# The last token tile's routing table stays in SBUF for the down stage

## The chip, the core and the metric

The kernel runs on one core of a Trainium2 chip (trn2). The metric is the device time of one execution in microseconds (us); lower is better. The engines are TensorE (PE, with its weight loads as PEld), VectorE (DVE), ScalarE (ACT), GpSimd (POOL) and SyncE (SP). Each runs its own instructions in order and waits for the others on semaphores. Transfers go over three DMA queues that share the core's 16 DMA engines: SyncE's, ScalarE's and GpSimd's.

## The reference, cut to what matters

The program is two transformer blocks over 512 tokens of width 1024, in float32. All that comes before the last layer is the same in both kernels. The last layer looks up experts for each token (128 x 128 = 16384 experts, 8 heads, 16 picks a head, so 128 picks a token):

```python
def chunk(xc):                      # 128 tokens at a time
    q = einsum('td,dhk->thk', xc, w_query) ...
    s = einsum('thpk,hpnk->thpn', q, sub_keys)
    top_s, top_i = top_k(s, 16)
    cand_i = top_i[..., 0, :, None] * 128 + top_i[..., 1, None, :]
    best_s, best_pos = top_k(cand_s, 16)
    idx = take_along_axis(cand_i, best_pos)      # 128 experts for each token
    g = softmax(best_s)
    u = take(expert_u, idx);  v = take(expert_v, idx)
    act = gelu(einsum('td,thkd->thk', xc, u))
    return einsum('thk,thkd->td', g * act, v)
x = x + peer_ffn(...)
```

## The kernel before, in words

The 512 tokens are four tiles of 128. Tile 0 is done by picks: GpSimd gathers, for each of its 128 picks, one row of `expert_u` per token into `ring` (four slots of 128x1024, line 556), VectorE takes the dot with `h_row` (line 1613), and later the same with rows of `expert_v`, added into `y` (line 1735). Tiles 1 to 3 (384 tokens, `TD`) are done densely. In the up stage TensorE computes for each of 128 columns m the 128 experts of this column times all 384 tokens (`row_group`, lines 1765 to 1767), ScalarE takes the gelu into `act_out` (line 938) and stores it to DRAM, `expert_acts[m]` (line 930, `store_acts`). In the down stage, for each m, the activations are multiplied by a routing table that is zero where an expert isn't picked, and TensorE multiplies the product with `expert_v` (`out_rows`, lines 2183 to 2185, 18 matmuls a group).

The routing table of one token tile is `spread`, 128 x 128 x 128 float32, 64 KB in each partition, at 100 to 164 KB. It is made for tiles j = 0, 1, 2 one after the other while the up stage runs: in 16 columns a tile, `rows` (VectorE, one-hot rows), `weigh` (ScalarE), `sums` (TensorE, line 2142) and `take_rows` (ScalarE, line 967). After each, in a gap of columns (`GAPS`: 8, 8 and 16), the table is written to DRAM, `expert_weights[j]`, in eight pieces of 1 MB (line 994), since the next tile needs `spread` again. After the third, the place holds the tiles of the down stage: `we` at 100 KB, `x_back` (x, kept in DRAM since before the up stage and loaded back) at 116 and `y` at 132. So `x_back` is loaded once half of the third table is stored (line 998), and the down stage waits for the rest of it (`spilled_late`).

What sets the order is written out by hand. Every group of expert rows comes as `raw` (512 KB, SyncE's queue, four slots); ScalarE makes the high part `whi` (`hi`, line 575), VectorE the low part `wlo` (`lo`, line 1601), three groups ahead of TensorE. In the last gap VectorE does, for each column, one `low()` and then two or three dots (`dot`), each of which waits for its gather. In the last four columns a step of the down stage follows (`out_step`): on ScalarE `load_column` (lines 1013 and 1014: the table's column for three tiles into `g_ring`, the activations into `act_in`), on VectorE the product into `we32` (line 1723), on ScalarE its high part (line 1025), on VectorE its low part (line 1727). `out_step(3)` and later ones on ScalarE come behind the landing of the last column's store. TensorE does groups 0 to 3 of the down stage, then waits for `x_landed` and turns x into the banks (`turn_x`, line 2165), then does the other 124 groups.

Of the kernel before, what the change touches and what calls it, by code (L numbers as in the profile page):

```python
# [30 lines left out]
F32 = mybir.dt.float32  # L31
F32R = mybir.dt.float32r
# [6 lines left out]
P = 128  # L39
# [110 lines left out]
def build(nc, stream, ada, c_rows, smalls, consts, smalls2, consts2, keys, u_rows, xin, out):  # L150
# [149 lines left out]

    g_ring = place("g_ring", 177, [P, 4, TD], F32)
    act_out = place("act_out", 164, [P, 4, TD], F32)
    act_in = place("act_in", 183, [P, 4, TD], F32)
    we32 = place("we32", 189, [P, 2, TD], F32)

    we = place("we", 100, [P, WSLOTS, 2, TD], F32R)
    x_back = place("x_back", 116, [P, KT, T], F32)
    y = place("y", 132, [P, TT, D], F32)


    expert_weights = nc.dram_tensor("expert_weights", (DT, P, NK, P), F32).ap()

# [122 lines left out]
    spilled = sem("spilled")  # L435
    spilled_late = sem("spilled_late")
    acts_stored = [sem(f"acts_stored{s}") for s in range(4)]
# [54 lines left out]
    with nc.Block() as block:  # L492
# [73 lines left out]
        def _(act):  # L566
# [408 lines left out]
            for j in range(DT):  # L975
                if j:
                    act.wait_ge(spilled, 16 * PIECES * j)
                weigh(CHUNKS * j)
                for k in range(CHUNKS):
                    c = CHUNKS * j + k  # L980
                    hi(up + CHUNK_AT[j] + k + LOOK)
                    if k:
                        take_rows(c - 1)
                    if k + 1 < CHUNKS:
                        weigh(c + 1)
                    column(CHUNK_AT[j] + k, None, False)
                take_rows(CHUNKS * j + CHUNKS - 1)
                act.wait_ge(spread_ready, 2 * CHUNKS * (j + 1))
                for k in range(GAPS[j] - 4 * (j == DT - 1)):
                    pieces = (k,) if j == DT - 1 else (2 * k, 2 * k + 1)  # L990
                    for p in pieces:
                        if p < PIECES:
                            rows = slice(PIECE * p, PIECE * p + PIECE)
                            act.dma_start(expert_weights[j][:, rows, :], spread[:, rows, :]).then_inc(  # L994
                                spilled if j < DT - 1 or p < PIECES // 2 else spilled_late, 16)
                    if j == DT - 1 and k == PIECES:
                        act.wait_ge(spilled, 16 * PIECES * (DT - 1) + 16 * PIECES // 2)
                        act.dma_start(x_back[:, :, :], x_kept).then_inc(x_landed, 16)
                    column(CHUNK_AT[j] + CHUNKS + k, None)
# [3 lines left out]
            def load_column(m, i):  # L1003
# [6 lines left out]
                else:  # L1010
                    g = expert_weights[:, :, bass.ds(i * 4 + m, 1), :].rearrange("a n m t -> n a (m t)")
                    a = expert_acts[bass.ds(i * 4 + m, 1)].rearrange("a n t -> (a n) t")
                act.dma_start(g_ring[:, s, :].rearrange("p (a t) -> p a t", a=DT), g).then_inc(g_landed[s], 16)
                act.dma_start(act_in[:, s, :], a).then_inc(a_landed[s], 16)

            def out_step(m, i=None):

                if m >= AHEAD:
                    hi(down + m, i, 4)
                if m + 3 < NK:  # L1020
                    load_column(m + 3, i)
                act.wait_ge(we_mul, at(m + 1, i, 4))
                if m >= WSLOTS:
                    act.wait_ge(pe_groups, at(down + m - WSLOTS + 1, i, 4))
                act.activation(we[:, m % WSLOTS, 0, :], we32[:, m % 2, :], ACT.Copy).then_inc(we_hi_ready, 1)

# [4 lines left out]
            for k in range(4):  # L1031
                column(NK - 4 + k, None)
                if k:
                    out_step(k - 1)
            store_acts(NK - 1, None)
            act.wait_ge(ring_used, PICKS)
            act.activation(gel[:, :], dots[:, :], ACT.Gelu_apprx_tanh).then_inc(gel_ready, 1)
            act.wait_ge(spilled_late, 16 * PIECES // 2)
            for k in range(4):
# [17 lines left out]
        def _(dve):  # L1057
# [659 lines left out]
            def out_step(m):  # L1717
# [3 lines left out]
                if m >= 2:  # L1721
                    dve.wait_ge(we_ready, m - 1)
                dve.tensor_tensor(we32[:, m % 2, :], act_in[:, m % 4, :], g_ring[:, m % 4, :], ALU.mult).then_inc(we_mul, 1)
                if m >= AHEAD:
                    low()
                dve.wait_ge(we_hi_ready, m + 1)
                dve.tensor_tensor(we[:, m % WSLOTS, 1, :], we32[:, m % 2, :], we[:, m % WSLOTS, 0, :].bitcast(F32),  # L1727
                                  ALU.subtract).then_inc(we_ready, 1)

            def add_row(n=1):  # L1730
# [6 lines left out]
                cursor[1] += n  # L1737

            for k in range(4):
                low()  # L1740
# [21 lines left out]
        def _(pe):  # L1762
# [407 lines left out]
            def out_rows(m, i=None):  # L2170
# [5 lines left out]
                for tt in range(1, TT):  # L2176
# [3 lines left out]
                    for half in range(2):  # L2180
                        rh, rl = (w[:, c % R, 4 * half:4 * half + 4, :].rearrange("p b n -> p (b n)") for w in (whi, wlo))
                        bank = psum[2 * tt + half][:, :]
                        pe.matmul(bank, we[:, m % WSLOTS, 0, toks], rh, start=m == 0, stop=False, skip_group_check=True)  # L2183
                        pe.matmul(bank, we[:, m % WSLOTS, 1, toks], rh, start=False, stop=False, skip_group_check=True)  # L2184
                        mm = pe.matmul(bank, we[:, m % WSLOTS, 0, toks], rl, start=False, stop=last, skip_group_check=True)  # L2185
                    if last:
# [104 lines left out]
```

## Time and profile before

| | |
|---|---|
| time, median of 3 runs | 3367.31 us (3367.08 to 3372.91) |
| the profiled execution, its own time | 3378.14 us |
| its span in the trace | 3376.3 us |
| TensorE busy | 3223.0 us, 95% |
| VectorE, ScalarE, GpSimd busy | 60%, 39%, 41% |
| HBM read and written | 580.69 MB, 54.53 MB |

The span is what the trace covers of one execution. A busy share is over the whole span; what a change in one stage is worth has to be read from that stage. "PEclk" is the clock that TensorE was granted, as a share of full speed (2.4 GHz; the other level is 1.2 GHz, 0.5). A row with `<-` names what an engine waited for.

### The profile page before, as it was taken

The page shows a single profiled execution, that of the slowest core. Times are in us where ns is not written, and L with a number is a line of the kernel's source. Part 1 is how long each engine was busy: PE and PEld are TensorE (multiplying, and loading weights), DVE is VectorE, ACT ScalarE, POOL GpSimd, SP SyncE. Part 2 cuts the span into 40 slices and gives each one's busy share as a digit, 9 for nine tenths or more (in the row PEclk, how much of TensorE's full clock was granted, in tenths as well). Part 3 has the DMA queues.
Part 4 walks back from the last instruction along what each step waited for, and adds up shares of the span by engine and source line. Part 5 has one row for each costly group of instructions (what it writes and reads, how often), then busy time and mean ns, then how long its engine had stood idle before and what let it go on. Part 6 is the DMA issues. An engine that isn't in the chain of part 4 may idle for free. (4 is left out here: it accounts for less than half of the span.)

```text
span 3376.3 us, 44805 instructions
## 1 busy us (share of the span) xinstructions
PE 3223.0 (95%) x15268; PEld 2753.7 (82%) x15268; DVE 2039.0 (60%) x2980; ACT 1319.1 (39%) x2029; POOL 1371.8 (41%) x686
## 2 busy tenths in 40 slices
PE   6999889999999999999998899999989897999999
PEld 4888668888888888888876677999989896888887
DVE  5562386613653164411157668987957766888887
ACT  3222243323332233322244653244857652333333
POOL 3444335444544444444443224466423343222221
PEclk8999989999999999999999889999999998999999
DMA  6554325532654222222322003355888899999997
GB/s 251 195 189 144 106 88 205 195 110 81 216 191 145 95 89 99 94 93 95 106 81 75 25 32 113 102 172 172 293 322 306 291 349 363 342 361 361 366 358 273
DMA packets 237531, 636.91 MB, mean 189 GB/s; under 512 B 22880, under 2 KB 105056, under 8 KB 233824
## 3 DMA queue, kind: packets, MB, share of 16 engines
q1 hardware_dynamic: 89440, 324.78, 27.5%
q10 hardware_dynamic: 111104, 176.30, 14.8%
q0 software_dynamic: 36864, 134.23, 11.2%
q8 instruction: 72, 1.18, 0.1%
q14 instruction: 51, 0.42, 0.0%
HBM read 580.69 MB, written 54.53 MB: 188 GB/s over the span
## 5 line engine op out<-in xcount | busy, mean ns | idle before, releaser
L532 POOL TENSOR_TENSOR wlo<-raw,whi 128x1024 fp32r<-128x1024 f32 x394 | 1022.4, 2598 | 1233.3 <-ACT whi L575 1232.7
L1765 PE MATMUL bank<-hhi,whi 128*128 128x512 f32 (+1 forms) x2688 | 1005.8, 374 | 51.4 <-DVE hlo L1328 22.1
L1766 PE MATMUL bank<-hlo,whi 128*128 128x512 f32 (+1 forms) x2688 | 997.2, 371 | 0.0
L1767 PE MATMUL bank<-hhi,wlo 128*128 128x512 f32 (+1 forms) x2688 | 996.6, 371 | 0.0
L575 ACT ACTIVATE whi<-raw 128x1024 fp32r<-128x1024 f32 x599 | 631.9, 1058 | 911.2 <-PE bank L1767 532.9
L1765 PEld LDWEIGHTS bank<-hhi,whi 128*128 128x128 f32 x2688 | 510.0, 190 | 123.8 <-issue 23.9
L1767 PEld LDWEIGHTS bank<-hhi,wlo 128*128 128x128 f32 x2688 | 509.4, 190 | 66.8
L1766 PEld LDWEIGHTS bank<-hlo,whi 128*128 128x128 f32 x2688 | 510.0, 190 | 66.1 <-issue 0.7
L1064 DVE CUSTOM_DVE_ANT_0 ada_raw<-ada_raw,cond_row 128x1024 f32<-128x1024 f32 x128 | 307.3, 2432 | 156.9 <-DMA ada_raw<-ada_dram 156.8
L1601 DVE TENSOR_TENSOR wlo<-raw,whi 128x1024 fp32r<-128x1024 f32 x205 | 250.7, 1223 | 161.8 <-ACT whi L575 140.2
L2183 PE MATMUL bank<-whi,we 128*128 128x512 f32 x768 | 300.4, 391 | 9.4 <-DVE we L1727 6.1
L556 POOL DMA_INDIRECT ring<-u_rows_dram,cell_u x128 | 179.2, 1400 | 298.0 <-DVE dots L1613 278.7
L2184 PE MATMUL bank<-whi,we 128*128 128x512 f32 x768 | 299.9, 390 | 0.0
L2185 PE MATMUL bank<-wlo,we 128*128 128x512 f32 x768 | 299.7, 390 | 0.0
L556 POOL DMA_INDIRECT ring<-stream_dram,cell_v x128 | 140.9, 1101 | 365.1 <-DVE y L1735 354.9
L1765 PE MATMUL bank<-uhi,whi 128*128 (+1 forms) x704 | 273.9, 389 | 0.0
L1766 PE MATMUL bank<-ulo,whi 128*128 (+1 forms) x704 | 273.9, 389 | 0.0
L1767 PE MATMUL bank<-uhi,wlo 128*128 (+1 forms) x704 | 273.9, 389 | 0.0
L644 ACT ACTIVATE uhi<-u 128x512 f32 (+1 forms) x88 | 55.6, 632 | 421.7 <-DVE u L1207 419.1
L1207 DVE TENSOR_TENSOR u<-silu,bank 128x512 f32<-128x512 f32 x85 | 58.2, 685 | 260.1 <-PE bank L1767 215.6
L2183 PEld LDWEIGHTS bank<-whi,we 128*128 128x128 f32 x768 | 144.8, 189 | 40.7 <-issue 4.9
L1613 DVE CUSTOM_DVE_ANT_0 ring<-ring,h_row 128x1024 f32<-128x1024 f32 x128 | 153.2, 1220 | 36.8 <-DMA ring<-u_rows_dram,cell_u 36.6
(326 smaller groups left out, 4063.6 us busy)
## 6 DMA issues: line engine op xcount, KB each, us to landing
raw<-stream_dram SPq DMA_DIRECT2D x599, 512.0 KB
ada_raw<-ada_dram ACTq DMA_DIRECT2D x128, 512.0 KB, 4.1
expert_acts<-act_out ACTq DMA_DIRECT2D x128, 192.0 KB
expert_weights<-spread ACTq DMA_DIRECT2D x24, 1024.0 KB
g_ring<-expert_weights ACTq DMA_DIRECT2D x128, 192.0 KB
act_in<-expert_acts ACTq DMA_DIRECT2D x128, 192.0 KB
first_raw<-ada_dram SPq DMA_DIRECT2D x8, 1024.0 KB, 18.1
x<-xin_dram ACTq DMA_DIRECT2D x1, 2048.0 KB, 7.1
```

Source lines behind the costliest of these rows:

```text
L532: pool.tensor_tensor(wlo[:, s, :, :], raw[:, s, :, :], whi[:, s, :, :].bitcast(F32), ALU.subtract).then_inc(lo_ready, 1)
L556: pool.indirect_dma_start(ring[:, q % RING, :], None, rows, bass.IndirectOffsetOnAxis(ap=cell[:, c:c + 1], axis=0)).then_inc(ring_landed[q ...
L575: act.activation(whi[:, s, :, :], raw[:, s, :, :], ACT.Copy).then_inc(hi_ready, 1)
L1064: dve.tensor_tensor_reduce(ada_raw[:, u % 2, :], ada_raw[:, u % 2, :], cond_row[:, :], 1.0, 0.0, ALU.mult, ALU.add, ada_dot[:, u % KT:u % ...
L1601: dve.tensor_tensor(wlo[:, s, :, :], raw[:, s, :, :], whi[:, s, :, :].bitcast(F32), ALU.subtract).then_inc(lo_ready, 1)
L1613: dve.tensor_tensor_reduce(ring[:, q % RING, :], ring[:, q % RING, :], h_row[:, :], 1.0, 0.0, ALU.mult, ALU.add, dots[:, q:q + 1]).then_in ...
L1765: pe.matmul(bank, whi[:, s, b, :], rhi, start=start, stop=False)
L1766: pe.matmul(bank, whi[:, s, b, :], rlo, start=False, stop=False)
L1767: return pe.matmul(bank, wlo[:, s, b, :], rhi, start=False, stop=stop)
L2183: pe.matmul(bank, we[:, m % WSLOTS, 0, toks], rh, start=m == 0, stop=False, skip_group_check=True)
L2184: pe.matmul(bank, we[:, m % WSLOTS, 1, toks], rh, start=False, stop=False, skip_group_check=True)
L2185: mm = pe.matmul(bank, we[:, m % WSLOTS, 0, toks], rl, start=False, stop=last, skip_group_check=True)
```

## The change

The third table (j = 2) isn't written to DRAM. It stays in `spread` through the down stage. `expert_weights` has two tiles, `g_ring` and its loads hold 256 tokens of a column, and the product on VectorE becomes two instructions: 256 tokens from `g_ring`, 128 from `spread`. The tiles of the down stage move to other places: the four slots of `we` become single tiles at 190, 193, 196 and 172 KB, `x_back` goes to 64 KB and `y` to 80 KB, where `hhi` and `hlo` are, which the last up column still reads. So the load of `x_back` moves behind the last column, right ahead of its store on ScalarE's queue. The waits for `spilled` (in the last gap) and `spilled_late` go; VectorE gets a wait for the whole table before its first `out_step`.

```diff
-    g_ring = place("g_ring", 177, [P, 4, TD], F32)
+    g_ring = place("g_ring", 177, [P, 4, TD - P], F32)
-    act_in = place("act_in", 183, [P, 4, TD], F32)
-    we32 = place("we32", 189, [P, 2, TD], F32)
-    we = place("we", 100, [P, WSLOTS, 2, TD], F32R)
-    x_back = place("x_back", 116, [P, KT, T], F32)
-    y = place("y", 132, [P, TT, D], F32)
-    expert_weights = nc.dram_tensor("expert_weights", (DT, P, NK, P), F32).ap()
+    act_in = place("act_in", 181, [P, 4, TD], F32)
+    we32 = place("we32", 187, [P, 2, TD], F32)
+    we = [place(f"we{s}", at_kb, [P, 2, TD], F32R) for s, at_kb in enumerate((190, 193, 196, 172))]
+    x_back = place("x_back", 64, [P, KT, T], F32)
+    y = place("y", 80, [P, TT, D], F32)
+    expert_weights = nc.dram_tensor("expert_weights", (DT - 1, P, NK, P), F32).ap()
...
                 for k in range(GAPS[j] - 4 * (j == DT - 1)):
-                    pieces = (k,) if j == DT - 1 else (2 * k, 2 * k + 1)
-                    for p in pieces:
-                        if p < PIECES:
+                    for p in (2 * k, 2 * k + 1):
+                        if j < DT - 1 and p < PIECES:
                             rows = slice(PIECE * p, PIECE * p + PIECE)
-                            act.dma_start(expert_weights[j][:, rows, :], spread[:, rows, :]).then_inc(
-                                spilled if j < DT - 1 or p < PIECES // 2 else spilled_late, 16)
-                    if j == DT - 1 and k == PIECES:
-                        act.wait_ge(spilled, 16 * PIECES * (DT - 1) + 16 * PIECES // 2)
-                        act.dma_start(x_back[:, :, :], x_kept).then_inc(x_landed, 16)
+                            act.dma_start(expert_weights[j][:, rows, :], spread[:, rows, :]).then_inc(spilled, 16)
                     column(CHUNK_AT[j] + CHUNKS + k, None)
...
-                act.dma_start(g_ring[:, s, :].rearrange("p (a t) -> p a t", a=DT), g).then_inc(g_landed[s], 16)
+                act.dma_start(g_ring[:, s, :].rearrange("p (a t) -> p a t", a=DT - 1), g).then_inc(g_landed[s], 16)
...
                 if k:
                     out_step(k - 1)
+            act.dma_start(x_back[:, :, :], x_kept).then_inc(x_landed, 16)
             store_acts(NK - 1, None)
             act.wait_ge(ring_used, PICKS)
             act.activation(gel[:, :], dots[:, :], ACT.Gelu_apprx_tanh).then_inc(gel_ready, 1)
-            act.wait_ge(spilled_late, 16 * PIECES // 2)
...
-                dve.tensor_tensor(we32[:, m % 2, :], act_in[:, m % 4, :], g_ring[:, m % 4, :], ALU.mult).then_inc(we_mul, 1)
+                dve.tensor_tensor(we32[:, m % 2, 0:TD - P], act_in[:, m % 4, 0:TD - P], g_ring[:, m % 4, :], ALU.mult)
+                dve.tensor_tensor(we32[:, m % 2, TD - P:TD], act_in[:, m % 4, TD - P:TD], spread[:, m, :], ALU.mult).then_inc(we_mul, 1)
...
+            dve.wait_ge(spread_ready, 2 * DT * CHUNKS)
             for k in range(4):
                 low()
                 dot(2 + (k == 3))
```

On ScalarE, in the last gap of the up stage, this stands before (the last of `spread`, then three columns; `act_out` is the gelu, `expert_acts<-act_out` its store):

```order
L967 ACTIVATE spread<-bank 128x128x4 [waits hot_used]
L967 ACTIVATE spread<-bank 128x128x4
L994 DMA expert_weights<-spread 128x2048 [waits spread_ready]
L575 ACTIVATE whi<-raw 128x1024 [waits pe_groups,raw_landed2]
L938 ACTIVATE act_out<-bank 128x384 [waits acts_stored0,pe_groups]
L930 DMA expert_acts<-act_out 128x384 [waits gelu_done]
L994 DMA expert_weights<-spread 128x2048
L575 ACTIVATE whi<-raw 128x1024 [waits pe_groups,raw_landed3]
L938 ACTIVATE act_out<-bank 128x384 [waits acts_stored1,pe_groups]
L930 DMA expert_acts<-act_out 128x384 [waits gelu_done]
```

and this after:

```order
L966 ACTIVATE spread<-bank 128x128x4 [waits hot_used]
L966 ACTIVATE spread<-bank 128x128x4
L574 ACTIVATE whi<-raw 128x1024 [waits pe_groups,raw_landed2,spread_ready]
L937 ACTIVATE act_out<-bank 128x384 [waits acts_stored0,pe_groups]
L929 DMA expert_acts<-act_out 128x384 [waits gelu_done]
L574 ACTIVATE whi<-raw 128x1024 [waits pe_groups,raw_landed3]
L937 ACTIVATE act_out<-bank 128x384 [waits acts_stored1,pe_groups]
L929 DMA expert_acts<-act_out 128x384 [waits gelu_done]
```

The eight stores are gone from between the columns, and so is the load of `x_back` that stood behind the eighth. On ScalarE, at the end of the up stage (the last step of the down stage that comes ahead of the last store, and the first behind it), before:

```order
L1025 ACTIVATE we<-we_182 128x384 [waits we_mul]
L930 DMA expert_acts<-act_out 128x384 [waits gelu_done]
L1037 ACTIVATE gel<-dots 128x128 [waits ring_used]
L575 ACTIVATE whi<-raw 128x1024 [waits acts_stored3,acts_stored2,raw_landed2,acts_stored1,pe_groups,acts_stored0,spilled_late]
L1013 DMA g_ring<-expert_weights 128x3x128 [waits we_mul]
```

and after:

```order
L1019 ACTIVATE we_185<-we_182 128x384 [waits we_mul]
L1029 DMA x_back<-x_kept 128x4096
L929 DMA expert_acts<-act_out 128x384 [waits gelu_done]
L1032 ACTIVATE gel<-dots 128x128 [waits ring_used]
L574 ACTIVATE whi<-raw 128x1024 [waits acts_stored3,raw_landed2,acts_stored2,pe_groups,acts_stored1,acts_stored0]
L1007 DMA g_ring<-expert_weights 128x2x128 [waits we_mul]
```

The load of `x_back` now stands directly ahead of the last store, for whose landing the next high part waits. On VectorE, a step of the down stage (`we_182` is `we32`), before:

```order
L1723 TENSOR_TENSOR we_182<-act_in,g_ring 128x384 [waits a_landed0,g_landed0]
L1727 TENSOR_TENSOR we<-we_182,we 128x384 [waits we_hi_ready]
L1601 TENSOR_TENSOR wlo<-raw,whi 128x1024 [waits hi_ready]
L1613 ISA ring,dots<-ring,h_row 128x1024 [waits ring_landed3]
L1613 ISA dots 128x1
```

and after:

```order
L1717 TENSOR_TENSOR we_182<-act_in,g_ring 128x256 [waits a_landed0,g_landed0]
L1718 TENSOR_TENSOR we_182<-act_in,spread 128x128
L1722 TENSOR_TENSOR we_183<-we_182,we_183 128x384 [waits we_hi_ready]
L1595 TENSOR_TENSOR wlo<-raw,whi 128x1024 [waits hi_ready]
L1607 ISA ring,dots<-ring,h_row 128x1024 [waits ring_landed3]
L1607 ISA dots 128x1
```

The product is two instructions instead of one; the rest of the step stands as it did.

## Rows read from the trace of the kernel before

**Rows 1.** The page, busy time of each engine.

```profile
PE 3223.0 (95%) x15268; PEld 2753.7 (82%) x15268; DVE 2039.0 (60%) x2980; ACT 1319.1 (39%) x2029; POOL 1371.8 (41%) x686
```

**Rows 2.** Busy time by stretch; columns as the first row names them.

```profile
core 0: us, PE busy (x) PEld busy (x) DVE busy (x) ACT busy (x) POOL busy (x), PEclk, DMA share, GB/s
2660.00:2740.00 80.00, 80.00 (x543) 80.00 (x542) 70.55 (x86) 64.55 (x153) 33.21 (x24) 1.00 0.86 283
...
2780.20:2796.00 15.80, 10.48 (x49) 9.82 (x48) 8.44 (x12) 3.19 (x5) 5.97 (x5) 0.89 1.03 424
2796.00:2801.00 5.00, 0.00 (x0) 0.00 (x0) 2.36 (x3) 1.26 (x2) 0.20 (x1) 0.54 0.99 419
2801.00:2820.50 19.50, 19.43 (x96) 19.20 (x96) 12.88 (x19) 3.77 (x6) 9.73 (x8) 0.85 1.04 399
...
2834.60:2855.10 20.50, 15.67 (x54) 11.98 (x55) 12.70 (x21) 5.66 (x10) 6.98 (x5) 0.77 0.90 313
...
2866.60:3372.30 505.70, 505.70 (x2233) 418.58 (x2231) 413.70 (x489) 191.41 (x242) 135.62 (x124) 1.00 0.95 342
2744.60:2832.80 88.20, 68.50 (x354) 66.26 (x352) 51.11 (x74) 19.90 (x26) 37.99 (x30) 0.90 1.02 406
...
2846.10:2852.20 6.10, 6.10 (x28) 5.05 (x28) 1.10 (x2) 0.75 (x3) 1.22 (x2) 1.00 0.91 334
```

**Rows 3.** ScalarE in order of time: start, duration, line, operation, idle before.

```profile
2743.50 0.49 ACT L938 ACTIVATE act_out<-bank 128x384 f32<-128x384 f32 x1 [1.54 <-PE bank L1767]
...
2764.30 0.49 ACT L938 ACTIVATE act_out<-bank 128x384 f32<-128x384 f32 x1 [2.12 <-PE bank L1767]
```

**Rows 4.** VectorE's waits, 2739 to 2867: us in total, times, longest.

```profile
DVE ring L1613 <- DMA ring<-u_rows_dram,cell_u: 36.6, 24, 3.6
```

**Rows 5.** The chain of waits, 2739 to 2867: shares, then start, us, what.

```profile
by line: DMA ring<-u_rows_dram,cell_u 61.6%; DVE ring L1613 8.5%; issue 6.2%; PE bank L2165 5.6%; DMA expert_acts<-act_out 4.5%; DVE wlo L1601 2.9%; ACT whi L575 2.4%; PE bank L2183 1.4%; POOL ring L556 1.3%; PE bank L2184 1.2%; PE bank L21
...
2740.89 1.07 ACT whi L575
...
2785.53 13.09 DMA ring<-u_rows_dram,cell_u
2798.64 1.23 DVE ring L1613
...
2832.87 0.48 DVE we L1723
...
2846.10 5.81 DMA expert_acts<-act_out
...
2859.46 7.14 PE bank L2165 x64
```

**Rows 6.** Gathers of `u_rows`, two stretches: count, ns, first and last start.

```profile
L556 POOL DMA_INDIRECT ring<-u_rows_dram,cell_u x27: 936/945/1682, 2744.6 to 2823.3; - x27
L556 POOL DMA_INDIRECT ring<-u_rows_dram,cell_u x14: 936/941/1938, 2801.7 to 2833.1; - x14
```

**Rows 7.** TensorE in order of time, at two starts.

```profile
2801.07 0.69 PE L1765 MATMUL bank<-hhi,whi 128*128 128x384 f32 x1 [7.25 <-DVE wlo L1601]
...
2855.10 0.47 PE L2183 MATMUL bank<-whi,we 128*128 128x512 f32 x1 [1.54 <-DVE we L1727]
```

**Rows 8.** DMA issues: queue, count, KB each, median us to landing.

```profile
expert_weights<-spread ACTq DMA_DIRECT2D x24, 1024.0 KB
g_ring<-expert_weights ACTq DMA_DIRECT2D x128, 192.0 KB
...
x_kept<-x ACTq DMA_DIRECT2D x1, 2048.0 KB, 6.3
...
x_back<-x_kept ACTq DMA_DIRECT2D x1, 2048.0 KB, 27.0
```

**Rows 9.** Two products on VectorE: count, ns min/median/max, first and last start.

```profile
L1723 DVE TENSOR_TENSOR we<-act_in,g_ring x128: 543/551/559, 2832.8 to 3356.1; 128x384 f32<-128x384 f32 x128
L1747 DVE TENSOR_TENSOR act_w<-gel,gain x1: 282/282/282, 2854.9 to 2854.9; 128x128 f32<-128x128 f32 x1
```

More of the change, by code:

```diff
@@ L435, in build @@
     spilled = sem("spilled")
-    spilled_late = sem("spilled_late")
     acts_stored = [sem(f"acts_stored{s}") for s in range(4)]
@@ L1024, in out_step @@
                     act.wait_ge(pe_groups, at(down + m - WSLOTS + 1, i, 4))
-                act.activation(we[:, m % WSLOTS, 0, :], we32[:, m % 2, :], ACT.Copy).then_inc(we_hi_ready, 1)
+                act.activation(we[m % WSLOTS][:, 0, :], we32[:, m % 2, :], ACT.Copy).then_inc(we_hi_ready, 1)
             for k in range(4):
@@ L1726, in out_step @@
                 dve.wait_ge(we_hi_ready, m + 1)
-                dve.tensor_tensor(we[:, m % WSLOTS, 1, :], we32[:, m % 2, :], we[:, m % WSLOTS, 0, :].bitcast(F32),
+                dve.tensor_tensor(we[m % WSLOTS][:, 1, :], we32[:, m % 2, :], we[m % WSLOTS][:, 0, :].bitcast(F32),
                                   ALU.subtract).then_inc(we_ready, 1)
@@ L2182, in out_rows @@
                         bank = psum[2 * tt + half][:, :]
-                        pe.matmul(bank, we[:, m % WSLOTS, 0, toks], rh, start=m == 0, stop=False, skip_group_check=True)
-                        pe.matmul(bank, we[:, m % WSLOTS, 1, toks], rh, start=False, stop=False, skip_group_check=True)
-                        mm = pe.matmul(bank, we[:, m % WSLOTS, 0, toks], rl, start=False, stop=last, skip_group_check=True)
+                        pe.matmul(bank, we[m % WSLOTS][:, 0, toks], rh, start=m == 0, stop=False, skip_group_check=True)
+                        pe.matmul(bank, we[m % WSLOTS][:, 1, toks], rh, start=False, stop=False, skip_group_check=True)
+                        mm = pe.matmul(bank, we[m % WSLOTS][:, 0, toks], rl, start=False, stop=last, skip_group_check=True)
                     if last:
```

## The prediction

> **What bounds the kernel now.** I read the busy table and the engines' times by stretch first. TensorE is busy 95% of the span [rows 1]. In the down stage, from 2866.6 us on, it is busy 505.70 of 505.70 us at full granted clock [rows 2]: what DMA carries there (342 GB/s) holds nobody up. So moving fewer bytes in that stage alone buys nothing. The other place where the third table costs something is its spill, between the last `sums` at about 2739 us and the steady down stage at 2866.6. There TensorE is busy 10.48 of 15.80 us, 0.00 of 5.00, 19.43 of 19.50 and 15.67 of 20.50, in all four stretches at a granted clock of 0.54 to 0.89, while DMA moves 399 to 424 GB/s with a busy share of 0.99 to 1.04 until 2820.5 [rows 2].
>
> How much is to be had: the first gap columns end at 2743.50 and, five columns on, 2764.30 [rows 3], so a column costs 4.16 us when nothing is missing. The sixteenth would end at 2743.50 + 15 x 4.16 = 2805.9. The four first down groups cost 4.08 us each (505.70 us over 124 groups) and the turning of x 7.14 us [rows 5], which gives 2829.4 with no wait at all. The turning ends at 2866.6. So 37 us are lost in this transition, and that is the ceiling.
>
> Who is waited for: the chain of waits in this stretch gives 61.6% to the gathers of `u_rows` into `ring`, one of them landing 13.09 us after its issue [rows 5]. VectorE stands 24 times before a dot for such a gather, 36.6 us in all [rows 4]; behind the dot in VectorE's order stands the low part `wlo` of the next group, and TensorE waits for that. From 2744.6 to 2823.3 there are 27 gathers, 78.7/26 = 3.03 us apart. In the stretch behind the spill (2801.7 to 2833.1, 14 gathers) they are 31.4/13 = 2.42 us apart [rows 6].
>
> **The change part by part.**
>
> *The eight stores of the third table go* (1024 KB each, [rows 8]): 8.4 MB, of which the first is issued just ahead of the high part at 2740.89 [rows 5] and is mostly done by 2744.6; I take 7.4 MB as left then. *x_back moves* out of this stretch too: 2.1 MB. *The first four loads of `g_ring`* shrink by a third of 192 KB, 0.3 MB together. From 2744.6 until VectorE makes the first product of the down stage at 2832.8, DMA carries 406 GB/s for 88.2 us = 35.8 MB [rows 2]. Left are 35.8 - 7.4 - 2.1 - 0.3 = 26.0 MB, at the same 406 GB/s 64.0 us: the first product comes at 2808.6, 24.2 us earlier (2832.8 is the L1723 piece of [rows 5]). The gathers would be 3.03 - 24.2/26 = 2.10 us apart. Bounds: if they stay 2.42 us apart as behind the spill (there DMA is at 1.04 with no store of the table left), the gain is 26 x 0.61 = 15.9 us. At the other end TensorE sets the pace: the low part of the first down group needs the high part, which needs gap column 13 done, at 2743.50 + 12 x 4.16 = 2793.4; with 1.07 for the high part and 1.23 each for the low part and two dots ([rows 5]; a dot and a low part take the same) the product is at 2798.2, a gain of 34.6 us. I take 24.2, by the bytes, since the rate of DMA hardly moves between these stretches (399 to 424 GB/s). The waits for `spilled_late` and `spilled` and some 0.5 us of issue per store on ScalarE's queue go as well; they ended no wait that the chain shows, and I count nothing.
>
> Is TensorE kept fed until its last column? At 2.25 gathers a column VectorE would need 4.7 us a column against 4.16, and starts with three groups of low parts in hand (12.5 us); over the twelve steps that matter it falls back by 12 x 0.57 = 6.8 us. So columns 7 to 16 no longer wait, and the last one ends near 2806. TensorE then waits some 4 us for the low part of the first product, as it does for later parts today.
>
> *From the first product to the store of the last column* nothing changes in what stands on the engines: 2832.87 to 2846.10 in [rows 5], 13.2 us. The store is issued at 2822.
>
> *x_back is now issued right ahead of that store, on the same queue*, and ScalarE takes no high part of group 3 before the store has landed (`acts_stored`). In the profile this wait is the 5.81 us piece of the chain, and TensorE starts group 3 3.2 us behind it, at 2855.10 [rows 5, 7]. Behind x_back it is longer. Bounds: the same 2048 KB took 6.3 us in a quiet stretch and 27.0 us where it was issued at 2775.2 amid everything [rows 8]; so the wait becomes 6.3 to 27 us. In flight at that point are x_back 2.1, the store 0.2, column 5's two loads 0.3, some 1 MB of the four first gathers of v and one `raw` 0.5: 4.1 MB, and the stretch of 2846.1 to 2852.2 carried 334 GB/s [rows 2], which makes 12 us if all must be through; the store need not wait for all, and I take 11. That is +5.2 us. Queued behind ScalarE's wait are the high parts of groups 3 to 7, behind them VectorE's low parts, and behind those TensorE's group 3 and the turning.
>
> By a rule of the Trainium skill the reload would be cheaper: "DMA: Bandwidth & Descriptors", Anatomy of one DMA, puts a transfer at about 2.0 us and its bytes over 436 GB/s, 6.8 us for this one (an estimate from that page); the quiet row, 6.3, is near it. The same page, in Queues, rings and completion order, has each DMA engine take turns between the queues that have work, and with that the 27.0 us row agrees. By the first alone, with the store half a us behind it, the sum below would be 3.7 us better.
>
> *Clock.* TensorE is through group 2 at 2853.6 (2855.10 less the 1.54 us that it idled, [rows 7]), 7.5 us after the store's issue; group 3 would now start 11 + 3.2 us after that issue, so it would stand for about 6.7 us. After the idle stretch of 7.25 us that ended at 2801.07 the first matmul took 0.69 us, and the granted clock of 2796 to 2801 is 0.54, of 2801 to 2820.5 0.85 [rows 2, 7]: 0.15 x 19.5 = 2.9 us lost. I add 2.8.
>
> *The product in two instructions* (256 columns from `g_ring`, 128 from `spread`): 0.551 us for 384 columns and 0.282 for 128 [rows 9] give (0.551 - 0.282)/256 = 1.05 ns a column and 0.417 for 256, so +0.15 us a group on VectorE. Its busy time there is 413.70 us over 124 groups = 3.34 of 4.08 us [rows 2]; what hides the 0.15 is the 0.74 left, and beyond it that high and low parts are made three groups ahead of TensorE. Cost 0. Without this cover it is 119 x 0.15 = 18 us. *The smaller `g_ring` loads in the steady stage, the single `we` tiles and other addresses*: 0, hidden by TensorE's 100%.
>
> **Sum.** -24.2 + 5.2 + 2.8 = -16.2 us. The profiled execution has a span of 3376.3 and took 3378.14 us: 3361.9. The median of the runs shown is 3367.31, 10.8 below it, and none of my terms depends on that: 3351.
>
> **Rivals.**
>
> A, *the room of the spill isn't won and the moved reload eats of it.* The gathers stay 2.42 us apart (15.9 us won), the store lands 13 us behind x_back (+7.2), the clock +2.8: -5.9, at 3361.4. For it: in rows 6 that pace holds although the spill is over, DMA at 1.04. Against: until 2834.6 x_back's tail, backlog of `raw` and the first loads were in that traffic too.
>
> B, *TensorE's columns alone set the pace*, and x_back lands as in the quiet row (+1.5, no clock loss): -34.6 + 1.5 = -33, at 3334. For it: in 2660 to 2740 TensorE never waits with gathers at 283 GB/s [rows 2]. Against: the gap has 2.25 gathers in 4.16 us where that stretch has 1.75 in 5.94.
>
> C, *x_back is as slow as it was*, 27.0 us [rows 8]: +21.2 + 2.8 against -24.2, -0.2 us: no change, 3367. Against: most of the traffic that slowed it is over by then.
>
> D, slower: *VectorE becomes the bound of the down stage.* The split product costs more than rows 9 allow, for instance because the second instruction reads `spread` where other traffic goes. It decides from 0.74 us a group on; at 1.0 us extra, the 119 groups give 0.26 x 119 = 31 us, less 16: +15, 3382. Against: 0.15 by the rows, and nothing like it in them. The Trainium skill speaks for the direction: "VectorE: DVE Perf Modes", The TRN2 errata, has every instruction with SBUF sources pay a fixed latency of about 151 cycles at 0.96 GHz, 0.157 us here (an estimate by the page). The two rows agree with it, and it stays under 0.74.
>
> That the change doesn't do what it says is no rival: in the order of instructions the eight stores are gone and every load of `g_ring` is a third smaller.
>
> **How the numbers follow.** The forecast (-10 to -25) 0.60, A 0.14, B 0.13, C 0.06, D 0.05, something else 0.02. What a measurement can tell from no change is 0.2%, 6.7 us. The forecast and B are beyond it, A half: faster 0.60 + 0.13 + 0.07 = 0.80; same 0.07 + 0.06 = 0.13; slower 0.07. The range takes in A and most of B: 3337 to 3364; the forecast's own is 3342 to 3357.
>
> **What would show it.** Gathers of the gap about 2.1 us apart, landing in 6 to 7 us; no idle TensorE before the end of the last up column near 2806; the first product near 2809; the last column's store landing about 11 us after its issue, with TensorE idle some 7 us before group 3 at lower clock behind it; the down stage again at 4.08 us a group with VectorE 0.15 us a group busier. Wrong it would be if the store's wait is over 20 us, if the gathers stay at 2.4 us or more, or if TensorE idles behind 2860.

## The result: 0.23% faster, half of what was forecast

| | before | changed |
|---|---|---|
| median of 13 runs on one chip | 3372.91 us (3367.08 to 3377.35) | 3365.10 us (3360.14 to 3370.45) |
| ratio of the times | 1 | 0.9977, 95% interval 0.9969 to 0.9985 |
| the profiled execution, its own time | 3378.14 us | 3363.04 us |
| its span | 3376.3 us | 3361.2 us |

The change wins 7.8 us in the medians, where 16 were forecast. The two profiled executions lie 15.1 us apart, but not all of that belongs to the change. I measure from the start of the last activation that writes the third `spread` (t0: 2739.83 us before, 2733.78 changed). From there to the start of the last matmul of the turning of x it is 126.5 us before and 117.5 changed: 9.0 us won. From that matmul to the end it is 510.0 us in both. The other 6 us lie ahead of t0, where both kernels do the same work; what they are stands under hardware below.

Busy time by stretch of the changed kernel (from, to, length; busy us and number of instructions of TensorE, its weight loads, VectorE, ScalarE, GpSimd; granted clock, DMA share, GB/s):

```profile
2738.80:2808.90 70.10, 63.49 (x352) 62.21 (x351) 50.11 (x74) 18.66 (x26) 39.20 (x30) 0.97 1.00 370
2808.90:2822.10 13.20, 8.13 (x19) 5.96 (x20) 10.83 (x20) 4.09 (x7) 6.24 (x5) 0.51 0.96 346
2822.10:2835.15 13.05, 8.18 (x37) 6.43 (x35) 1.10 (x3) 0.44 (x2) 1.23 (x2) 1.00 0.80 299
2835.15:2851.60 16.45, 13.52 (x84) 12.24 (x85) 11.18 (x21) 8.56 (x12) 0.00 (x0) 0.79 0.78 260
2851.60:3356.00 504.40, 504.40 (x2227) 417.66 (x2226) 420.89 (x607) 190.75 (x241) 143.46 (x124) 1.00 0.92 327
```

The last row answers to the down stage in [rows 2]: TensorE is busy all the time in both, VectorE does 420.89 us instead of 413.70 in about the same length, and DMA moves 327 GB/s instead of 342. Nobody there gains or loses. The first row answers to 2744.6 to 2832.8 of before: the same work of the last gap in 70.1 us instead of 88.2, but at 370 GB/s and not at 406.

The chain of waits of the changed kernel, from the last `spread` to the turning (start, us, what; "..." marks pieces left out):

```profile
by line: DMA ring<-u_rows_dram,cell_u 39.9%; DVE ring L1607 11.1%; DMA expert_acts<-act_out 10.7%; issue 7.2%; PE bank L2161 6.0%; DVE wlo L1595 4.6%; ACT whi L574 3.4%; PE bank L2179 2.5%; PE bank L1763 2.3%; PE bank L1762 2.3%; PE bank L1
...
2745.78 7.94 DMA ring<-u_rows_dram,cell_u
...
2788.91 8.49 DMA ring<-u_rows_dram,cell_u
...
2808.76 0.34 DVE we L1717
2809.09 0.27 DVE we L1718
...
2822.08 12.84 DMA expert_acts<-act_out
2835.15 1.06 ACT whi L574
...
2844.38 7.14 PE bank L2161 x64
```

Against [rows 5]: the share of the gathers fell from 61.6% to 39.9%, a piece of them from 13.09 to some 8 us, and the store of the last column rose from 5.81 to 12.84 us. VectorE still waits 17 times for a gather, 19.4 us in all ([rows 4]: 24 times, 36.6):

```profile
DVE ring L1607 <- DMA ring<-u_rows_dram,cell_u: 19.4, 17, 2.4
```

TensorE's last column now ends 72 us behind t0, and its three longest idle times lie behind that (start, duration, and in brackets how long it stood and for what):

```profile
2810.64 0.76 PE L2179 MATMUL bank<-whi,we 128*128 128x512 f32 x1 [4.76 <-DVE we L1722]
...
2816.87 0.80 PE L2179 MATMUL bank<-whi,we 128*128 128x512 f32 x1 [3.33 <-ACT act_out L937]
...
2838.08 0.77 PE L2179 MATMUL bank<-whi,we 128*128 128x512 f32 x1 [7.80 <-DVE we L1722]
```

The first two stood in the kernel before as well (4.61 us at 2834.63, 3.26 at 2840.79); the third was 1.54 us [rows 7] and is what the moved load of x_back made of it.

### The profile page after: what moved, and what is told of

Same layout as the page of the kernel before. It is cut to its first block and busy times, and to the rows that moved or that the text cites. A ratio compares the mean times of both kernels' runs of the same rounds, so it can differ in the third digit from the quotient of the medians.

```text
span 3361.2 us, 44926 instructions
## 1 busy us (share of the span) xinstructions
PE 3213.1 (96%) x15268; PEld 2745.9 (82%) x15268; DVE 2046.6 (61%) x3108; ACT 1317.9 (39%) x2029; POOL 1378.5 (41%) x686
## 5 line engine op out<-in xcount | busy, mean ns | idle before, releaser
L2179 PE MATMUL bank<-whi,we 128*128 128x512 f32 x768 | 301.5, 393 | 15.9 <-DVE we L1722 12.6
L555 POOL DMA_INDIRECT ring<-stream_dram,cell_v x128 | 148.3, 1159 | 366.7 <-DVE y L1730 356.1
L2181 PEld LDWEIGHTS bank<-wlo,we 128*128 128x128 f32 x768 | 145.4, 189 | 30.6
## 6 DMA issues: line engine op xcount, KB each, us to landing
expert_weights<-spread ACTq DMA_DIRECT2D x16, 1024.0 KB, 13.9
```

The lines of the kernel that those rows point to most:

```text
L555: pool.indirect_dma_start(ring[:, q % RING, :], None, rows, bass.IndirectOffsetOnAxis(ap=cell[:, c:c + 1], axis=0)).then_inc(ring_landed[q ...
L2179: pe.matmul(bank, we[m % WSLOTS][:, 0, toks], rh, start=m == 0, stop=False, skip_group_check=True)
L2181: mm = pe.matmul(bank, we[m % WSLOTS][:, 0, toks], rl, start=False, stop=last, skip_group_check=True)
```

## The experiments

The two theories on the gap: **R**, the gathers of the last gap are paced by the round trip of a ring slot (issued, landed, dot, issued again); **B**, as the prediction had it, by the bytes that DMA must carry. A slot's round is all of that path, from one issue into a slot to the next into the same slot. On the end of the transition: **Q**, the last store is late because 2 MB stand ahead of it on its queue, and group 3 needs it. The kernels below ran in three series, each beside the kernel before on a chip of its own; "before" was at a median of 3375.12 us for the first four, 3371.24 for the next four and 3372.57 for the last. Places in time are read from each trace, in us behind t0; "distance" is that between issues of neighbouring gathers in the gap, and "turning ends" is the start of its last matmul. Since "before" differs by some us from one series to the next, and the changed kernel ran in none of the three, I compare kernels of different series by their ratios (0.1% is 3.4 us). Four or five runs give a ratio to within 0.15 to 0.2%, 5 to 7 us, so the gains of e2, e3, e5 and e6 over the changed kernel, 8 to 10 us each, can't be told from one another by their times; what each edit did is read from its trace. The expectations put the changed kernel's first product at 75.3 us; it is 74.9 counted from t0.

| | distance | first product | last store | group 3 | turning ends | median | ratio to before (95%) |
|---|---|---|---|---|---|---|---|
| before | 3.03 | 93.0 | 106.3 | 115.3 | 126.5 | 3372.91 | 1 |
| changed | 2.34 | 74.9 | 88.3 | 104.3 | 117.5 | 3365.10 | 0.9977 (0.9969 to 0.9985) |
| e1, three slots | 2.95 | 89.3 | 105.2 | 119.5 | 132.0 | 3378.36 | 1.0012 (1.0001 to 1.0022) |
| e2, a fifth slot | 2.28 | 68.7 | 82.1 | 98.1 | 110.9 | 3356.82 | 0.9951 (0.9931 to 0.9970) |
| e3, store ahead of x_back | 2.51 | 79.1 | 92.8 | 101.0 | 112.2 | 3357.45 | 0.9949 (0.9930 to 0.9968) |
| e4, stores back in | 2.96 | 90.9 | 104.3 | 120.0 | 133.9 | 3379.39 | 1.0014 (1.0003 to 1.0024) |
| e5, wait moved | 2.43 | 77.3 | 91.4 | 97.9 | 110.1 | 3357.73 | 0.9954 (0.9939 to 0.9969) |
| e6, even dots | 2.47 | 70.1 | 82.3 | 96.5 | 110.0 | 3355.45 | 0.9947 (0.9932 to 0.9962) |
| e7, e2 and e5 and early store | 2.23 | 67.5 | 75.7 | 89.4 | 100.5 | 3351.00 | 0.9936 (0.9921 to 0.9951) |
| e8, e7 and even dots | 2.17 | 61.7 | 70.5 | 83.2 | 94.3 | 3339.54 | 0.9907 (0.9891 to 0.9922) |
| e9, kernel before, a fifth slot | 3.10 | 90.0 | 103.5 | 111.9 | 123.1 | 3373.02 | 0.9996 (0.9986 to 1.0005) |

In e6 and e8 the gap begins with more dots done, so the 26 distances counted (gathers 96 to 122) start ahead of t0.

**e1: three ring slots.**

```diff
-RING = 4
+RING = 3
```

> The changed kernel with three ring slots for the gathered rows instead of four, nothing else. Theory R (the last gap is paced by the round trip of a slot: gather issued, landed, dot, issued again; with four slots 27 gathers are 2.34 us apart): with three slots they are 2.34 x 4/3 = 3.1 us apart, less what a shorter landing gives back, so 2.8 to 3.1; first product 12 to 20 us later than the 75.3 us behind the last spread of the changed kernel; time about +12 to +20 us. Rival B (the bytes on the DMA engines set the pace, as the prediction had it): the bytes are the same, so the gathers stay 2.3 to 2.4 us apart and the time does not change. Rival P (TensorE's 4.16 us a column): no change either.

The gathers went from 2.34 to 2.95 us apart, the first product came 14 us later, and the ratio rose by 0.35%, 12 us. The bytes are the same, so bytes alone don't set the pace, against theory B: with three slots it is the slots. Whether four slots leave room too is for e2 to show. Three slots x 2.95 = 8.8 us a round against four x 2.34 = 9.4: a slot's round even got shorter in the lighter traffic, as the lower end of the expectation allowed. The first 50 us from about t0, in the changed kernel, in the one with three slots, and in the kernel before (the three traces in this order; the last number is DMA's GB/s):

```profile
2733.60:2783.60 50.00, 50.00 (x290) 50.00 (x290) 36.66 (x52) 18.87 (x26) 27.51 (x20) 1.00 0.96 350
```
```profile
2739.20:2789.20 50.00, 46.06 (x263) 45.10 (x261) 29.91 (x42) 17.66 (x24) 21.05 (x17) 1.00 0.90 301
```
```profile
2739.80:2789.80 50.00, 43.98 (x240) 42.70 (x239) 27.50 (x38) 16.15 (x22) 19.66 (x15) 0.97 1.01 403
```

DMA carried 350, 301 and 403 GB/s. In e3 and e5, whose gap is that of the changed kernel, it carried 324 and 336, with distances of 2.51 and 2.43 us: four slots give 324 to 350, always below the 403 with the stores.

**e2: a fifth slot**, at 193 KB, which is free between the last `sums` and `out_step(1)`, for gathers 96 to 119. `SLOT` lists for each gather its slot, how often that was used before, and by which gather last.

```diff
+WIDE = (PICKS - 32, PICKS - 8)        # range(5) slots here, range(4) elsewhere
...
+    ring_more = place("ring_more", 193, [P, D], F32)
...
-                if q >= RING:
-                    pool.wait_ge(ring_used, q - RING + 1)
+                s, _, last = SLOT[q]
+                if last is not None:
+                    pool.wait_ge(ring_used, last + 1)
+                if s == 4 and last is None:
+                    pool.wait_ge(hot_used, DT * CHUNKS)
```

> The changed kernel with a fifth slot, at 193 KB, for the gathers 96 to 119 of the last gap alone. Theory R: 2.34 x 4/5 = 1.87 us apart where nothing else binds, and by the 26.0 MB at 406 GB/s not under 2.1, so 1.9 to 2.15; first product 5 to 8 us earlier than in the changed kernel, and the time 5 to 8 us less, if the last four columns don't bind. Rival B (bytes): still 2.3 to 2.4 us apart, landings longer in proportion (6.5 to over 8 us), no gain.

The first product came 6.2 us earlier than in the changed kernel's trace (8.4 earlier than the mean of the three traces with four slots: changed, e3, e5), and by the ratios the kernel is 9 us faster than the changed one. The distance is 2.28 us and not 1.9 to 2.15, though, so theory R alone missed: 4.6 us of the 6.2 is that gather 96 goes out 4.6 us earlier, the rest that they run a little closer. DMA moved 374 GB/s up to 2785 and 401 behind that, where the first loads of the down stage join:

```profile
2733.30:2785.00 51.70, 51.70 (x300) 51.70 (x299) 41.53 (x60) 19.13 (x26) 32.80 (x24) 1.00 1.00 374
2785.00:2802.00 17.00, 14.66 (x85) 14.34 (x83) 11.44 (x16) 2.88 (x4) 9.01 (x7) 1.00 1.04 401
```

So four slots had left room, and the fifth fills part of it. What binds with five is not shown: 374 GB/s is still below 403, and of a slot's round, 5 x 2.28 = 11.4 us, a gather's landing takes a median of 8.2, where in the changed kernel it took 7.7 of 9.4. The slot now stands longer between landing and next issue. TensorE has no idle time before its last column ends.

**e9: the same fifth slot in the kernel before.**

> The kernel before (eight stores of the third table, early x_back, everything as it was) with the fifth slot for gathers 96 to 119. Theory R+B (four slots bound the gap only where DMA has room; with the stores in it DMA is full, 403 GB/s and a share of 1.01 to 1.04): the gathers land later in proportion, 10.5 to 12 us instead of 9.0, and the first product comes 0 to 3 us earlier than the 93.0 us behind the last spread; time -3 to +1 us. Pure theory R (round trip whatever the traffic): the gap's gathers 3.03 x 4/5 = 2.4 us apart, first product 12 to 15 us earlier, time -12 us or better.

The ratio is 0.9996, no change that can be told; the distance 3.10 instead of 3.03, and 411 GB/s in the first 50 us:

```profile
2738.70:2788.70 50.00, 44.08 (x250) 42.81 (x249) 28.11 (x39) 15.83 (x21) 21.23 (x16) 1.00 1.02 411
```

With the stores in the gap, one more gather in flight makes each land later. A gather of this gap landed after a median of 13.9 us here, and after 10.5 in e4, which has the stores and four slots (first this run, then e4; min/median/max):

```profile
DMA to landing us min/median/max: 4.8/13.9/17.6
```
```profile
DMA to landing us min/median/max: 5.4/10.5/13.7
```

The slot is not worth quite nothing: gather 96 goes out 5.1 us earlier, the first product comes 3.0 us earlier, and among runs of like mean granted clock (0.976 and more, and below) the medians are 3368.9 against 3371.0 us and 3373.6 against 3376.3, 2 to 3 us less. Theory R wanted 12 us or more. So the two theories each hold in their place: before, the gap is bound by what DMA can carry, changed, mainly by its four slots. The step from one to the other is where the forecast went wrong. The same slot is worth 6 to 9 us in one kernel and at most 3 in the other.

**e4: the stores put back into the changed kernel**, to a place that nothing reads.

```diff
+    scratch = nc.dram_tensor("scratch", (P, NK, P), F32).ap()
...
+                        if j == DT - 1 and k < PIECES and p == 2 * k:
+                            rows = slice(PIECE * k, PIECE * k + PIECE)
+                            act.dma_start(scratch[:, rows, :], spread[:, rows, :]).then_inc(spilled, 16)
```

> The changed kernel, and the third table is also written to DRAM in the last gap, in the eight pieces of 1 MB as before, to a place that nothing reads; x_back stays behind the last column. This prices the stores alone. Theory R and the forecast both: 8.4 MB more on DMA; the first product comes at 85 to 93 us behind the last spread instead of 75.3, gathers 2.9 to 3.0 us apart, time +10 to +17 us, so slower than the kernel before, since the late x_back stays. If the early x_back was the larger part of what slowed the gathers before, the stores alone cost under 6 us.

The first product came 16 us later, and the ratio rose by 0.37%, 12 us. So the stores alone are nearly all that slowed the gap; the early load of x_back, still absent here, makes the 2 us of the 18 between the two kernels that are left, which is less than the gap varies by (4 us, see e3). And with stores and the late x_back together the kernel is slower than before: the moved load is the price of the change, and it is real.

**e3: the last store ahead of x_back.**

```diff
-            act.dma_start(x_back[:, :, :], x_kept).then_inc(x_landed, 16)
             store_acts(NK - 1, None)
+            act.dma_start(x_back[:, :, :], x_kept).then_inc(x_landed, 16)
```

> The changed kernel with the last column's store issued ahead of the load of x_back instead of behind it; two lines change places. Theory Q (the store lands late because 2 MB stand ahead of it on its queue, and TensorE's group 3 waits for it): the store lands in 5 to 7 us instead of 12.8, group 3 starts 9 to 10 us behind the issue instead of 15.9, and x_back lands 11 to 13 us behind its issue, about when group 3 ends; the turning starts at once or 1 us late; no half clock in group 3. Gain 6 to 9 us. Rival (the store is late because all queues are full then, wherever it stands): it lands in 10 to 13 us and nothing is gained.

The chain of this kernel at the store, and ScalarE in order of time:

```profile
2826.68 5.09 DMA expert_acts<-act_out
...
2832.01 1.07 ACT whi L574
```
```profile
2826.68 0.35 ACTq L929 DMA_DIRECT2D expert_acts<-act_out  x1
2827.07 0.45 ACTq L1030 DMA_DIRECT2D x_back<-x_kept  x1
```

The store landed in 5.09 us instead of 12.84, group 3 started 8.3 us behind its issue instead of 16.0, and the turning began 12.4 us behind it instead of 22.1. x_back landed in 10.9 us, hidden. So the stretch that the edit touches is 9.7 us shorter, and by the ratios the kernel is 9 us faster than the changed one, as theory Q says, by exchanging two lines. Up to the store this kernel is instruction for instruction the changed one, and its first product came at 79.1, not at 74.9: the gap itself varies by some 4 us from execution to execution.

**e5: the wait moved.** Columns 6 to 10, which `out_step(3)` to `out_step(7)` load, were stored long before.

```diff
-            for k in range(4):
-                act.wait_ge(acts_stored[k], 16 * NK // 4)
             for m in range(3, 8):
                 out_step(m)
+            for k in range(4):
+                act.wait_ge(acts_stored[k], 16 * NK // 4)
```

> The changed kernel; ScalarE's wait for the landing of all stores of activations stands behind out_step(7) instead of ahead of out_step(3) (the columns loaded until then, 6 to 10, were stored long before). The load of x_back stays ahead of the last store. Theory Q (the late group 3 is that wait alone): the high part of group 3 comes within 2 us of the store's issue instead of 13.1, group 3 follows group 2 with no idle TensorE, 11 to 12 us behind the store's issue less 4, and the turning, which needs x_back, starts 11.5 to 13 us behind the issue instead of 22.1: the same as with the two lines swapped (12.4). Gain on the changed kernel 8 to 10 us. Rival (TensorE or VectorE isn't ready either): group 3 stays 12 us or more behind the store's issue.

The chain of this kernel no longer has the store in it, but x_back itself:

```profile
2829.26 11.86 DMA x_back<-x_kept
2841.12 0.04 issue
2841.17 7.41 PE bank L2161 x64
```

The store itself, behind x_back, took 14.4 us to land here, and nobody waited for it. The high part of group 3 came 1.0 us behind the store's issue instead of 13.1, group 3 followed group 2, and TensorE stood 0.77 us for x_back. The turning began 11.5 us behind the store; by the ratios the kernel is 8 us faster than the changed one. So it was that wait alone that held group 3 up, and the two repairs (e3, e5) are worth the same within what the runs can tell.

**e6: the dots spread evenly.** Four of the 36 dots of the last gap move to the sixteen columns ahead of it, in which the third table is made: two dots in each of these columns, and two in each of the last sixteen.

```diff
-                    dot(2 - (k % 4 == 3))
+                    dot(2 - (k % 4 == 3 and j < DT - 1))
...
-                    dot(2 + (k % 4 == 3) if j == DT - 1 else k % 2)
+                    dot(2 if j == DT - 1 else k % 2)
...
-                dot(2 + (k == 3))
+                dot(2)
```

> The changed kernel with the dots of tile 0 spread otherwise: two in each of the sixteen columns in which the third table is made (before, 14 in eight columns' pairs: 7 in four) and two in each of the sixteen last columns instead of nine in four. So 32 gathers fall into the last gap, not 36. Theory R (the gap is paced by a slot's round trip, 2.34 us a gather): the first product comes 3 to 4 gathers earlier, 7 to 9 us, at 66 to 68 us behind the last spread; TensorE has nearly no idle time before its last column, and the columns in which the table is made stay at 5.95 us each, since VectorE has 5.78 us of work in them. Time -6 to -9 us. Rival: VectorE becomes the bound where the table is made, four columns get 0.5 to 1 us longer and eat 2 to 4 us.

The first product at 70.1 is 4.8 us earlier than in the changed kernel's profile (7 us earlier than the mean of 77 over the three traces with the same gap); by the ratios it is 10 us faster. Expected were 66 to 68; with 2.47 us the distance is no shorter, the gain is the four gathers fewer. Nothing was eaten where the table is made: t0 is 2733.9 us here and 2733.8 in the changed kernel.

**e7 and e8: together**, with the last store and x_back right behind the last column's gelu, ahead of `out_step(2)`. Both have the fifth slot and the moved wait; e8 has the even dots as well.

```diff
                 column(NK - 4 + k, None)
+                if k == 3:
+                    store_acts(NK - 1, None)
+                    act.dma_start(x_back[:, :, :], x_kept).then_inc(x_landed, 16)
                 if k:
                     out_step(k - 1)
-            act.dma_start(x_back[:, :, :], x_kept).then_inc(x_landed, 16)
-            store_acts(NK - 1, None)
```

> The changed kernel with the fifth slot, the last store and x_back issued right behind the last column's gelu (ahead of out_step(2)), and the wait for the stores behind out_step(7). If the two waits are independent, their gains add: fifth slot 6.2 us at the first product, and the turning at 25 to 26 us behind the first product instead of 35.5 in the changed kernel: 15 to 17 us faster than the changed kernel. Rival: 2 MB of x_back amid the last gathers delay the last dots, and 3 to 5 us are given back.

> As the one before, with the even dots as well. Once TensorE never idles until its last column, the first product can't come before about 61 to 63 us behind the last spread (columns of 4.16 us and the low part of the first group). So of the even dots' 7 to 9 us only 3 to 6 remain over the fifth slot's 68.7: another 3 to 6 us, in all 18 to 22 us faster than the changed kernel, 26 to 31 faster than before. If bytes on DMA now bind (26 MB less 2.1 at 400 GB/s = 60 us), the same end is reached.

e7 is 0.41% or 14 us faster than the changed kernel by the ratios, and 17 in the traces (100.5 against 117.5), where 15 to 17 were expected; the turning begins 26.0 us behind the first product instead of 35.5, so the gains of slot and store add, as far as the runs can tell. e8, in which the fifth slot serves gathers 100 to 121, is 31.7 us below the kernel before, ratio 0.9907 (expected: 26 to 31), and 0.70% or 24 us below the changed one; the traces say 23.2 us (94.3 against 117.5). Expected against the changed kernel were 18 to 22. In e8 TensorE is busy all the time from t0 to the end of the last column, and DMA carries 395 GB/s with no store of the table in the gap:

```profile
2733.20:2798.90 65.70, 65.70 (x381) 65.70 (x380) 52.20 (x75) 23.79 (x33) 37.77 (x28) 1.00 1.02 395
```

So the 370 GB/s of the changed kernel were no ceiling for loads. This is the fastest of all the kernels here.

## Why the prediction was right or wrong

**The place and the ceiling: right.** The down stage did not move (510.0 us in both), all of the gain is in the transition.

**The bytes: right. The rate at which they go: wrong, and this is the step that failed.** In the changed kernel, DMA carries 370 GB/s for 70.1 us = 25.9 MB until the first product; 26.0 were worked out. But I divided them by "the same 406 GB/s", on the ground that the rate hardly moves between stretches. It did not move because something kept the queues full in all of them: the stores, then x_back, then the first loads of the down stage. In the changed kernel those loads are all that is left of this, and the rate is 406 GB/s only where they join:

```profile
2738.80:2791.50 52.70, 52.48 (x303) 52.16 (x303) 38.45 (x57) 18.17 (x25) 30.48 (x24) 1.00 0.99 358
2791.50:2808.90 17.40, 11.01 (x51) 10.04 (x50) 11.66 (x18) 0.49 (x1) 8.72 (x7) 0.88 1.04 406
```

Ahead of them, in the first 50 us, the gathers of four slots reach 324 to 350 (changed, e3, e5), three slots 301 (e1), five 374 (e2), and with the stores a fifth slot brings the gathers no closer (e9). So the gathers came 2.34 us apart instead of 2.10, and the first product came 18.1 us earlier instead of 24.2 in the profile, 13.9 and 15.7 in the two other traces with the same gap (e3, e5): 15.9 on average (all three against the one trace of before). That is rival A's term, 15.9, from the distance of 2.42 in [rows 6], and the total of -5.9 that A gave is nearer to the measured -7.8 than the forecast's -16.2; A had a chance of 0.14. A gave no reason why the distance should hold, and its rows come from a stretch with 399 GB/s, so that the number came out to the tenth is luck in part. I had read those rows as bytes, too ("DMA at 1.04"), and set them aside.

**Kept fed until the last column: not quite.** TensorE stood 3.6 us in all ahead of late columns, 3.0 of them at once, and the last one ended 72.1 us behind t0 where 66 were forecast. That follows from the same step: at 2.34 us a gather VectorE needs 5.3 us a column, not 4.7.

**From first product to store: right**, 13.4 us for the 13.2 forecast.

**x_back ahead of the store: right in kind, small in size.** The store's wait was 12.84 us for the 11 forecast (5.81 before), and group 3 began 16.0 us behind the issue instead of 14.2: +7.0 us where +5.2 stood in the sum. x_back itself landed in 11.4 us. The estimate of 6.8 us by the Trainium skill's "DMA: Bandwidth & Descriptors", Anatomy of one DMA, comes from a fit per transfer to those that GpSimd issues, where ScalarE issues this one; here the measured 11.4 us decide, with gathers of v under way beside it. The 6.3 us of [rows 8], the lower bound of the forecast, were those of the transfer the other way, `x_kept<-x`.

**The clock: right in kind.** Group 3 took 6.1 us until the turning instead of 4.2: 1.9 us lost for the 2.8 forecast. The granted clock of 2835.15 to 2851.60 is 0.79.

**The split product: right that it costs nothing, its size too large.** The two instructions take 0.418 and 0.283 us for the 0.551 of one [rows 9], but the second starts before the first ends: 0.34 + 0.27 = 0.61 us in the chain above, +0.06. VectorE's busy time over the down stage's 124 groups rose by 7.2 us, 0.06 a group, where 0.15 was forecast.

So the sum is -18.1 + 0.1 + 7.0 + 1.9 = -9.1 us, -9.0 as read from the two profiles, against -16.2. The rate makes 6.1 of the difference and the wait 1.8; the clock gives 0.9 back. With the average of the gap over three traces the sum is about -7, and the medians say -7.8. The range of 3337 to 3364 missed the 3365.1 also because it stood on a median of three runs of before, 3367.31, at the low end of what 13 runs gave (3372.91): a gain of 7.8 us from there is 3359.5. That is a matter of the base; the step that failed is the rate.

## What to carry to other kernels

A transfer rate read while queues are full is no rate for the time when they are not: where a change takes traffic away, ask how many transfers can be in flight, and divide the round trip by that, before dividing bytes by a bandwidth. The longer of the two times counts. A large load should not stand in the queue ahead of a small store that others wait for; exchanging the two lines was worth as much as the whole change (9 us against 8). And a wait that covers more than its next user needs should stand where the need begins.

## What the runs showed of the hardware that was not expected

By the number of ring slots, the rate of DMA in the same gap was 301 GB/s (three), 324 to 350 (four, three traces), 374 (five), 395 (five, with the even dots), and 403 to 411 with the stores beside them, at which point a fifth slot only made the gathers land later (e9). A busy share of DMA near 1 tells little about that: it is 0.96, 1.00 and 1.01 for 350, 374 and 403 GB/s, and 0.92 in the down stage at 327 GB/s, where nobody waits.

The 6 us ahead of t0 are mostly the clock that TensorE is granted in a stage where it idles often. From 1930 to 1975 us, the same work in both kernels, before and changed:

```profile
1930.00:1975.00 45.00, 43.27 (x172) 33.33 (x170) 25.11 (x60) 29.81 (x75) 11.27 (x13) 0.70 0.00 1
```
```profile
1930.00:1975.00 45.00, 41.50 (x189) 31.32 (x188) 28.23 (x66) 33.24 (x81) 14.13 (x16) 0.85 0.00 1
```

0.70 against 0.85 of full clock, and 172 against 189 matmuls in 45 us. The traces fall into two groups, t0 at 2737.8 to 2739.8 (before, e1, e5, e7, e9) and at 2733.5 to 2733.9 (changed, e2, e3, e4, e6, e8), whatever the kernel; in this stretch all of the first have 0.70 and all of the second 0.85. The other runs show the same: of the 41 runs of the kernel before in the three series, those with a mean granted clock of 0.976 or more have medians of 3371.9, 3370.9 and 3371.0 us, the rest 3375.9, 3375.8 and 3376.3. So about 5 us of the 10 that runs of one kernel spread by go with the clock. The edits have no part in it, since all of this lies ahead of them; what decides which clock an execution gets stays open. All runs of e2, e6 and e8 have 0.976 or more, where "before" beside them had both kinds, so their ratios flatter them by up to 3 us.
